# A decoder trunk with a mixture of experts: the loop over expert pairs turns at another place, and the last pair stands behind it

**Profiler page.** How to read it: one execution, slowest core, us unless ns; L and a number is a source line. 1 busy time by engine, 2 the same in 40 slices (tenths; PEclk the granted TensorE clock), 3 DMA queues, 4 the chain that set the end, 5 groups by cost and what they waited for, 6 DMA issues and landing times.

```text
span 1585.5 us, 24104 instructions
## 1 busy us (share of the span) xinstructions
PE 1555.0 (98%) x9052; PEld 1358.9 (86%) x9052; DVE 1204.2 (76%) x1079; ACT 1003.0 (63%) x996; POOL 82.5 (5%) x82
## 2 busy tenths in 40 slices
PE   8999999999999999999999999999999999999998
PEld 7899999899998999999788888888878888788886
DVE  5596675554455597675788998989979899898996
ACT  5773545544444774645577776777767777677775
POOL 3012100000000112100000000000000000000000
PEclk9999999999999999999999999999999999999999
DMA  7334554454554234555479998999978999799993
GB/s 271 132 120 175 185 186 158 163 200 173 197 186 162 91 134 160 188 198 200 159 289 372 358 367 328 349 374 348 375 300 345 375 351 371 305 338 382 350 363 140
DMA packets 57247, 405.07 MB, mean 255 GB/s; under 512 B 6848, under 2 KB 6976, under 8 KB 8656
## 3 DMA queue, kind: packets, MB, share of 16 engines
q1 hardware_dynamic: 56016, 399.77, 67.1%
q0 software_dynamic: 1152, 4.26, 0.8%
HBM read 402.96 MB, written 1.05 MB: 255 GB/s over the span
## 4 chain that ended last, share of the span: by engine, by line
PE 91%; ACT 3%; DVE 3%; issue 1%; POOL 0%; DVEq 0%; ACTq 0%; POOLq 0%
PE ps L1581 28%; PE ps L1583 28%; PE ps L1582 28%; PE ps L2135 1%; PE ps L1852 1%; PE ps L1648 1%; DVE wlo L973 1%; ACT whi L880 0%; ACT whi L500 0%; DVE wlo L1482 0%; PE ps L1664 0%; PE ps L1768 0%; PE ps L2087 0%; PE ps L2088 0%; PE ps L1914 0%
## 5 line engine op out<-in xcount | busy, mean ns | idle before, releaser
L1482 DVE TENSOR_TENSOR wlo<-raw_e,whi 128x2048 fp32r<-128x2048 f32 x261 | 597.6, 2292 | 72.6 <-ACT whi L880 66.9
L880 ACT ACTIVATE whi<-raw_e 128x2048 fp32r<-128x2048 f32 x261 | 499.8, 1916 | 56.0 <-PE ps L1583 43.2
L973 DVE TENSOR_TENSOR wlo<-raw,whi 128x2048 fp32r<-128x2048 f32 x113 | 269.3, 2387 | 121.1 <-ACT whi L500 120.9
L500 ACT ACTIVATE whi<-raw 128x2048 fp32r<-128x2048 f32 x113 | 216.4, 1916 | 105.3 <-PE ps L1583 104.4
L1581 PE MATMUL ps<-whi,xn_r 128*128 128x512 f32 x696 | 278.9, 401 | 0.6 <-issue 0.6
L1583 PE MATMUL ps<-wlo,xn_r 128*128 128x512 f32 x696 | 272.4, 391 | 0.0
L1582 PE MATMUL ps<-whi,o_both 128*128 128x512 f32 x696 | 271.2, 390 | 0.0
L1581 PE MATMUL ps<-u_hi,whi 128*128 128x256 f32 x912 | 260.5, 286 | 0.5 <-DVE wlo L973 0.5
L1582 PE MATMUL ps<-u_hi,wlo 128*128 128x256 f32 x912 | 257.9, 283 | 0.0
L1583 PE MATMUL ps<-u_lo,whi 128*128 128x256 f32 x912 | 257.9, 283 | 0.0
L1581 PEld LDWEIGHTS ps<-u_hi,whi 128*128 128x128 f32 x912 | 174.7, 192 | 6.2 <-issue 3.5
(11 more groups left out here) (341 smaller groups left out, 2054.9 us busy)
## 6 DMA issues: line engine op xcount, KB each, us to landing
raw_e<-units SPq DMA_DIRECT2D x264, 1024.0 KB, 4.9
raw<-units SPq DMA_DIRECT2D x115, 1024.0 KB, 4.8
xtok<-mem POOLq DMA_DIRECT2D x2, 1024.0 KB, 5.5
xc<-gain_rows POOLq DMA_DIRECT2D x4, 512.0 KB, 6.7
h<-x SPq DMA_DIRECT2D x2, 512.0 KB, 3.9
out<-xn SPq DMA_DIRECT2D x1, 512.0 KB, 2.7
out<-xn SPq DMA_DIRECT2D x2, 256.0 KB, 2.6
wdt<-w_dt SPq DMA_DIRECT2D x1, 64.0 KB, 3.8
```

The lines of the kernel that those rows point to most:

```text
L500: act.activation(whi[:, u % HL, :], raw_at(u), ACT.Copy).then_inc(hi_made, 1)
L880: act.activation(whi[:, (MOE0 + j) % HL, :], raw_e[:, (RAW + j) % RAW_E, :], ACT.Copy).then_inc(hi_made, 1)
L973: dve.tensor_tensor(out=wlo[:, u % HL, :], in0=raw_at(u), in1=whi[:, u % HL, :].bitcast(F32), op=ALU.subtract).then_inc(lo_made, 1)
L1482: dve.tensor_tensor(out=wlo[:, (MOE0 + j) % HL, :], in0=raw_e[:, (RAW + j) % RAW_E, :], in1=whi[:, (MOE0 + j) % HL, :].bitcast(F32), op=AL ...
```

**Timings so far.**

| what | value |
| --- | --- |
| time, three runs | 1587.09 us median (1585.77 to 1587.41) |
| profiled execution, its own time | 1587.21 us |
| profiled execution, span of the page | 1585.5 us |
| mean granted TensorE clock | 0.998 of full speed |
| PE busy | 1555.0 us (98%) |
| DVE busy | 1204.2 us (76%) |
| ACT busy | 1003.0 us (63%) |
| PE in the chain that ended last | 91% |

**Computes.**

```python
def swiglu(u, w_gate, w_up, w_down):
    return (jax.nn.silu(u @ w_gate) * (u @ w_up)) @ w_down

def moe_ffn(u, w_router, w_gate, w_up, w_down):
    logits = (u @ w_router).astype(jnp.float32)
    top_val, top_idx = lax.top_k(logits, TOP_K)
    top_w = jax.nn.softmax(top_val, axis=-1)
    combine = jnp.sum(jax.nn.one_hot(top_idx, N_EXPERTS, dtype=jnp.float32) * top_w[..., None],
                      axis=-2).astype(u.dtype)
    out = jnp.zeros_like(u)
    for e in range(N_EXPERTS):
        out = out + combine[..., e:e + 1] * swiglu(u, w_gate[e], w_up[e], w_down[e])
    return out
...
    return rmsnorm(h, final_norm)
```

**Modification.** The gather, the splits 0 to 2 of the next pair and the finish of the previous one move from the top of the loop body to its end, on ACT, DVE and PE alike; the order of the work on each engine is kept. Pair 0 now ends with them too. The loop runs over one pair fewer, and the last pair is written out behind it, without them. The counts of the semaphores are moved to match.

```diff
-            def pair(m, first):
+            def pair(m, first, last=False):
...
-                else:
-
-                    for b in range(2):
-                        gathered(at(4, b + 1), b, 6 + b)
-                    hT_out(-1)
-                    split_e(0)
-                    for b in range(2, 4):
-                        gathered(at(4, b + 1), b, 4 + b)
-                    split_e(1)
-                    y_half(at(EU2, MOE0))
-                    split_e(2)
                 for c in range(1 if first else 0, CH2):
...
+                if last:
+                    return
+                for b in range(2):
+                    gathered(at(4, b + 5), b, 6 + b)
+                hT_out(CH2 - 1)
+                split_e(EU2)
+                for b in range(2, 4):
+                    gathered(at(4, b + 5), b, 4 + b)
+                split_e(EU2 + 1)
+                y_half(at(EU2, MOE0 + EU2))
+                split_e(EU2 + 2)
+
             pair(0, True)
             act.wait_ge(r_done, 1)
-            n_more = act.value_load(visits_i[0:1, 0:1], min_val=NE // 2 - 1, max_val=NE - 1)
+            n_more = act.value_load(visits_i[0:1, 0:1], min_val=NE // 2 - 2, max_val=NE - 2)
             with act.Fori(0, n_more) as m:
                 act.activation(silu_one[:, :], one[:, 0:1], ACT.Silu)
                 pair(m, False)
-
-            act.wait_ge(e_turn, n_more * CH2 + CH2)
+            act.activation(silu_one[:, :], one[:, 0:1], ACT.Silu)
+            pair(n_more, False, last=True)
+
+            act.wait_ge(e_turn, n_more * CH2 + 2 * CH2)
...
-                def finish_previous():
-
-                    pe.wait_ge(selT_out, at(2, 0))
-                    pe.wait_ge(w_out_s, at(2, 0))
-                    pe.wait_ge(sel_made, at(2 * NT, 2 * NT))
+                def gather_next():
+
+                    pe.wait_ge(selT_out, at(2, 2))
+                    pe.wait_ge(w_out_s, at(2, 2))
+                    pe.wait_ge(sel_made, at(2 * NT, 4 * NT))
                     gather(0, NEXT_BANKS)
-                    turn_e(-1, 1)
-                    down_e(-2, MOE0 - 2, 1, 0, False, False)
-                    pe.wait_ge(ue_lo_out, at(4, 2))
-                    gather(1, NEXT_BANKS)
-                    down_e(-1, MOE0 - 1, 2, 1, False, True)
+                    turn_e(CH2 - 1, 1)
...
-                    finish_previous()
                     pe.wait_ge(ue_lo_out, at(4, 2))
                     gate_up_e(0, MOE0, 0, 0, 0, 0, False)
...
-                steps(CH - 1, 0, 1, down=False)
+                steps(CH - 1, 0, 1, before_down=None if last else gather_next, down=not last)
+                if not last:
+                    pe.wait_ge(ue_lo_out, at(4, 6))
+                    gather(1, NEXT_BANKS)
+                    down_e(CH2 - 1, MOE0 + EU2 - 1, 2, 1, False, True)
...
             with pe.Fori(0, n_more) as m:
                 pair(m, False)
+            pair(n_more, False, last=True)
```

More of the change, by code:

```diff
@@ L403, in _ @@
             sp.wait_ge(r_done, 1)
-            n_more = sp.value_load(visits_i[0:1, 0:1], min_val=NE // 2 - 1, max_val=NE - 1)
-            with sp.If(n_more > NE // 2 - 1):
+            n_more = sp.value_load(visits_i[0:1, 0:1], min_val=NE // 2 - 2, max_val=NE - 2)
+            with sp.If(n_more > NE // 2 - 2):
                 load_again(NUNITS, AHEAD, PASS)
@@ L1436, in visit_count @@
                 link(dve.tensor_scalar(visits[:, 1:2], visits[:, 0:1], 128.5, float(NE // 2), ALU.is_gt, ALU.mult))
-                link(dve.tensor_scalar(visits[:, 2:3], visits[:, 1:2], float(NE // 2 - 1), None, ALU.add))
+                link(dve.tensor_scalar(visits[:, 2:3], visits[:, 1:2], float(NE // 2 - 2), None, ALU.add))
                 dve.tensor_copy(visits_i[:, :], visits[:, 2:3]).then_inc(r_done, 1)
@@ L1509, in pair @@
                     hT_out(0)
[L1510 to L1520, removed]
                 for c in range(1 if first else 0, CH2):
@@ L1547, in pair @@
                         split_e(4)
-                    if c == CH + 3:
+                    if c == CH + 3 and not last:
                         dve.wait_ge(w_ps, at(2, 2))
                         select(lambda v: bass.ds(at(2, v + 2), 1))
+                if last:
+                    return
+                for b in range(2):
+                    gathered(at(4, b + 5), b, 6 + b)
+                hT_out(CH2 - 1)
+                split_e(EU2)
+                for b in range(2, 4):
+                    gathered(at(4, b + 5), b, 4 + b)
+                split_e(EU2 + 1)
+                y_half(at(2, 2))
+                split_e(EU2 + 2)
             pair(0, True)
             dve.wait_ge(r_done, 1)
-            n_more = dve.value_load(visits_i[0:1, 0:1], min_val=NE // 2 - 1, max_val=NE - 1)
+            n_more = dve.value_load(visits_i[0:1, 0:1], min_val=NE // 2 - 2, max_val=NE - 2)
             with dve.Fori(0, n_more) as m:
                 pair(m, False)
-            dve.wait_ge(e_hi, n_more * CH2 + CH2)
+            pair(n_more, False, last=True)
+            dve.wait_ge(e_hi, n_more * CH2 + 2 * CH2)
             dve.tensor_tensor(out=hT_lo[:, 1, 0, :], in0=ps[:, 3, 0:256], in1=hT_hi[:, 1, 0, :].bitcast(F32),
@@ L2222, in pair @@
                     steps(i, 1, 1)
-                steps(CH - 1, 0, 1, down=False)
+                steps(CH - 1, 0, 1, before_down=None if last else gather_next, down=not last)
[3 more added lines that the diff above has]
+                    down_e(CH2 - 1, MOE0 + EU2 - 1, 2, 1, False, True)
             pair(0, True)
             pe.wait_ge(r_done, 1)
-            n_more = pe.value_load(visits_i[0:1, 0:1], min_val=NE // 2 - 1, max_val=NE - 1)
+            n_more = pe.value_load(visits_i[0:1, 0:1], min_val=NE // 2 - 2, max_val=NE - 2)
             with pe.Fori(0, n_more) as m:
                 pair(m, False)
+            pair(n_more, False, last=True)
             def last(chunk, j, par):
-                pe.wait_ge(lo_made, n_more * EU2 + (MOE0 + EU2 + chunk + 1))
-                pe.wait_ge(e_lo, n_more * CH2 + (CH2 + chunk + 1))
+                pe.wait_ge(lo_made, n_more * EU2 + (MOE0 + 2 * EU2 + chunk + 1))
+                pe.wait_ge(e_lo, n_more * CH2 + (2 * CH2 + chunk + 1))
                 for a in range(2):
@@ L2250, in _ @@
             last(-2, 1, 0).then_inc(unit_used, 1)
-            pe.wait_ge(e_act, n_more * CH2 + CH2)
+            pe.wait_ge(e_act, n_more * CH2 + 2 * CH2)
             for f in range(2):
@@ L2254, in _ @@
             ins.then_inc(e_turn, 1)
-            pe.wait_ge(e_add, n_more * 8 + 5)
-            pe.wait_ge(selT_out, n_more * 2 + 2)
-            pe.wait_ge(w_out_s, n_more * 2 + 2)
+            pe.wait_ge(e_add, n_more * 8 + 13)
+            pe.wait_ge(selT_out, n_more * 2 + 4)
+            pe.wait_ge(w_out_s, n_more * 2 + 4)
             keep(0)
```

**Forecast.** The prediction took TensorE (PE) to bound the expert stage, losing time at pair borders. Turns costing 6.7 us, less 2.8 us for the one kept, gave about 3.9 us saved plus a little: 1583.0 us, range 1580.8 to 1586.2 us.

**Outcome.** The edit hardly moved the run time (-0.35%).

| kernel | median of its runs | against the kernel before |
| --- | --- | --- |
| before | 1586.04 us (7 runs) | |
| changed | 1581.03 us (7 runs) | ratio 0.9965, 95% interval 0.9955 to 0.9975 |

The kernel became faster by 0.35% (0.25 to 0.45%), 5.0 us between the medians. The spans of the two profiled executions differ by 6.1 us (1585.5 and 1579.4); that of the kernel before took 1587.21 us, 1.2 us more than its median, so the traces show somewhat more than the medians do.

The account below looks back on a forecast made before the run.

Parts of the forecast that it names:

- TensorE bounds this part: Expert stage: TensorE runs matmul after matmul inside a pair and loses time at borders between pairs, idling 2.00 us there.
- a turn costs 4.0 and 2.7 us: Borders with a loop turn, 199.1 and 197.8 us, against 195.1 us where the loop is only entered; 6.7 us in all.
- falls to the straight price: Border to the last pair, now reached by leaving the loop: should cost no more than the 195.1 us border without a turn.
- the turn which stays: Remaining turn, moved behind split 2: ScalarE's 2.51 us idle hides half of 5.03 us; priced at 2.8 us.
- VectorE would come late by its own turn: At the remaining turn: VectorE's turn fits into 3.90 us, so it comes about 2.5 us late; low parts are its tightest job.
- the border from pair 0: Border from pair 0 to pair 1: may gain a few tenths of a us from reading the count in the slack.
- The sum: Whole kernel: 6.7 us of turns minus 2.8 us for the remaining one, about 3.9 us less, plus a little: 1583.0 us.
- The strongest way to the other side: Entering and leaving the loop, just ahead of silu and split 3, each cost 2.8 us like the turn; ends near 1588.8 us.

**Why the prediction was right in direction and short in size.**

Main cause. ScalarE's loop turn lay on the path of TensorE twice, and now lies on it never. In the kernel before, ScalarE stood still for about 5 us at each turn, just where the next pair's gathered tokens had to be read out; TensorE waited about 2 us for them. The intervals between like instructions of neighbouring pairs were 199.1 and 197.8 us with a turn, 195.1 without. After the change they are 195.3 and 195.2 us: the turn that stays is hidden behind work, and the other is gone. When ScalarE alone was made to turn at the old place again, the interval went back to 197.3 us and the kernel to 1584.07 us (0.9985 of the kernel before, against 0.9965 for the changed one); with VectorE and TensorE alone turning there, it stayed at 195.4 us and 1580.58 us (0.9960).

Point by point:

- That TensorE bounds this part and loses time only at the borders between pairs: right. The changed kernel does the same matmuls and differs at the borders alone.
- That a turn costs 4.0 and 2.7 us over a border that runs straight on, 6.7 us in all: right as a reading of that trace, and 6.4 us of it came back. But the 4.0 us hold a dip of TensorE's clock (0.66 of full speed over 5 us), which stood behind one of the two turns only.
- That the border of the pair written out behind the loop falls to the straight price: right, 195.2 us. With only that half of the change made, the turn staying at the old place, that border fell to 195.3 us, and the other stayed at 199.0 us (1585.03 us in all).
- That the turn which stays costs 2.8 us at its new place: wrong, and this is the step that failed. It costs 0.1 to 0.2 us by the intervals, and a kernel without any turn took 1581.21 us against 1581.03 (ratios 0.9963 and 0.9965). I subtracted the idle time that ScalarE has there (2.5 us) from the whole idle time of the old place (5.03 us). But the idle time at a turn is what is left of it after the work already handed to the engine. Counted from the start of the last activation that had waited for TensorE, the turn took 3.2 us at the new place, and 3.0 us of activations (1.12 and 1.91 us) ran meanwhile; 0.31 us of idle time remained, in front of 2.00 us of waiting for TensorE.
- That VectorE would come late by its own turn: wrong. With its turn at the old place VectorE showed no gap; the 3.90 us that I took as a bound were a wait for ScalarE.
- That the border from pair 0 gains a few tenths: it did not, 195.1 us both times.
- The sum: 3.9 us and a little was forecast; the medians differ by 5.0 us, the ratio 0.9965 makes it 5.6 us, the spans 6.1 us. With 0.2 us in place of 2.8 us for the turn that stays, the sum would have been 6.5 us. That 1581.03 us still lies inside the range, near its low end, owes something to luck: the 6.7 us came from an execution 1.2 us above the median, which offset a part of the wrong term. The strongest way to the other side, three borders at 2.8 us each, did not come: entering and leaving the loop cost nothing at the new place.

How narrow the new place is was shown by shifting ScalarE's turn by one instruction. Behind the next pair's first silu, 0.38 us of issued work hides nearly nothing: 2.41 us idle, splits 3 and 4 late, TensorE waiting 2.6 us, 1585.56 us. Ahead of split 2, with 1.12 us of issued work: 2.15 us idle, TensorE waiting 1.5 us for a low part, 1583.09 us. Two things are needed, then: a turn with two long activations ahead of it, and a wait for TensorE behind it.

Why the two turns of the kernel before differed (4.0 and 2.7 us) is seen in the windows of that kernel (stretch, its length, busy time of PE, PEld, DVE, ACT and POOL with counts, granted clock, DMA share, GB/s):

```profile
1170.00:1178.00 8.00, 5.75 (x35) 4.69 (x34) 4.08 (x5) 2.96 (x6) 0.00 (x0) 1.00 0.83 305
1178.00:1183.00 5.00, 5.00 (x24) 4.55 (x23) 3.49 (x3) 3.54 (x4) 0.00 (x0) 0.66 0.12 21
...
1378.00:1383.00 5.00, 5.00 (x27) 4.29 (x27) 4.90 (x4) 4.23 (x6) 0.00 (x0) 1.00 0.23 56
```

Behind the first turn's wait the granted clock was 0.66 over 5 us, a mixture of 2.4 and 1.2 GHz; behind the second it stayed at 1.00. A mean of 0.66 over 5 us of matmuls is, as an estimate, up to 1.7 us of work put off (0.34 of 5 us), enough for the 1.3 us between them. In the changed kernel the clock is 1.00 in the same stretch:

```profile
1170.00:1178.00 8.00, 7.70 (x51) 6.90 (x50) 6.65 (x7) 4.52 (x8) 0.00 (x0) 1.00 0.94 381
1178.00:1183.00 5.00, 5.00 (x24) 4.12 (x23) 3.71 (x4) 4.66 (x4) 0.00 (x0) 1.00 0.62 228
```

The same dip came back in the trace of the kernel with the last pair written out and the turn at the old place (interval 199.0 us):

```profile
1178.00:1183.00 5.00, 5.00 (x23) 4.63 (x24) 3.75 (x4) 3.50 (x4) 0.00 (x0) 0.66 0.13 16
```

It did not in that with ScalarE alone turning there (197.3 us):

```profile
1177.00:1183.00 6.00, 5.64 (x32) 5.02 (x33) 5.06 (x6) 5.23 (x5) 0.00 (x0) 1.00 0.13 40
```

So by these traces, one of each kernel, a turn at the old place costs 2.2 to 2.7 us, and 1.3 to 1.7 us more if the clock dips. The other executions agree. Of 38 of the kernel before that were timed beside the experiments, the nine with a mean granted clock of 0.999 took 1585.35 to 1586.48 us, and the five with 0.996 took 1588.36 to 1589.34 us. The changed kernel showed 0.999 in all seven and they lay within 1.3 us of each other. With the wait of TensorE gone, most of the spread is gone too.

What a turn does in its 2.8 to 5.2 us is partly seen. Between 1170 and 1175 us of the kernel before, where ScalarE stood still, and between 1180.5 and 1184 us of the changed one, at its turn, the table of DMA queues shows:

```profile
q1 hardware_dynamic: 238, 1.70, 96.8%
q14 instruction: 2, 0.02, 0.8%
```

```profile
q1 hardware_dynamic: 108, 0.75, 54.6%
q14 instruction: 1, 0.01, 0.6%
```

The columns are packets, MB and share. Two packets of instructions came in during the long turn, beside weight traffic of 96.8%, and one during the short one, beside 54.6%. The packets of queue q14 follow ScalarE's turn. With ScalarE alone turning at the old place its packets came when they did in the kernel before; with VectorE and TensorE alone turning there they came as in the changed kernel (1175.4 and 1182.1 us); with no loop there was none from 1155 to 1205 us. The table has these packets by windows of 0.1 us, beside the starts of ScalarE's last activation that had waited for TensorE and of `silu_one`, the activation behind the turn (us):

| ScalarE's turn | last activation that had waited | packet ahead | packet of the turn | `silu_one` |
| --- | --- | --- | --- | --- |
| old place, kernel before | 1170.16 | 1170.6 | 1173.6 | 1175.43 |
| old place, ScalarE alone | 1170.06 | 1170.4 | 1173.5 | 1175.29 |
| new place, changed kernel | 1180.69 | 1174.6 | 1182.3 | 1183.92 |
| ahead of split 2 | 1180.97 | 1174.1 | 1182.6 | 1184.24 |
| behind the next pair's first silu | 1186.43 | 1173.9 | 1187.5 | 1189.23 |

The last packet ahead of `silu_one` is called that of the turn here. In all five ScalarE went on 1.6 to 1.8 us behind it. That packet came 1.1 to 1.6 us after the last wait at the three later places, and 3.4 us after it at the old one, where another packet stood only 3.0 to 3.1 us ahead of it.

The Trainium skill, Runtime: NRT & Kernel Launch, "Instruction fetch mechanics", states that a taken branch whose target isn't among the pages held forces a fetch before execution can go on, and calls that a reason to unroll fully. The trace agrees with the first as far as it shows: a packet came in 1.6 to 1.8 us before ScalarE went on, in all five cases. Full unrolling gained nothing over the changed kernel (1581.21 us). The Trainium skill, Advanced Engine Details and Errata, "Sequencer and Instruction Queues", says that engine instructions are pushed into a queue, and others can be read while control instructions are handled. The idle times at the turn agree with the queue: 0.31 us with 3.0 us of activations handed over ahead of it, 2.15 us with 1.12 us and 2.41 us with 0.38 us. That others are read meanwhile is shown by no run here.

Left open: whether the packet just ahead is what makes the turn take 5.2 us from the last wait at the old place and 2.8 to 3.3 us at the three later ones. It fits the times above but was not varied by itself. Queueing with other engines' turns is excluded, since ScalarE alone there still idled 4.84 us. The weight traffic is a weaker candidate: behind the next pair's first silu the turn was the shortest (2.8 us) with a share of 81.4%, against 3.2 us at 54.6% at the new place.

**What to carry to other kernels.**

Count a loop's turn per engine, from the last instruction ahead of it that had to wait; the work issued behind that wait hides it, and what is left matters only if another engine stands behind it. That is shown here for ScalarE; for VectorE and TensorE only that their turns cost nothing at either place. So put the turn of each engine's stream behind its longest already released work and in front of a wait, and check both neighbours: here one instruction earlier cost 1.8 us at the border and one later 3.6 us. To price a border, lay one instruction of each iteration beside its like; a border without the suspected cost is a control that the trace already holds.

**What the runs showed that I had not expected.**

- The idle time of ScalarE at a turn ran from 0.31 to 5.03 us for the same loop, by the place of the turn alone.
- The turns of TensorE and VectorE, over the same pairs of experts, could be put at either place at no cost (1580.58 us with both at the old one).
- A wait of 2 us of TensorE was followed by a granted clock of 0.66 over 5 us at one border and by 1.00 at the next, at nearly the same wait (1.8 and 2.0 us).
